# Products of the first chunk by input tile, its weights over a second DMA queue, and the first norm's inverse with tokens across partitions

## The edit

Weights 0 to 7 and the gate weights are loaded by ScalarE's queue instead of SyncE's, and the identity follows the fifth input tile. While the input tiles of the first chunk arrive, TensorE computes products 0, 1 and 2 in the order of `FIRST_ORDER`; product 3 goes to PSUM bank 3, which the sum of squares of the next chunk then waits for. Low parts of weights 0 to 7 are all made on VectorE (before, GpSimd made 2, 4 and 5), one after an input tile, and the gate weights are split in two halves. The first sum of squares is made with tokens across partitions: 4 groups of 105 tokens, one output column each. Root and reciprocal act on 105 x 4 values; VectorE puts them on diagonals, a matmul with ones spreads them to all partitions, and ScalarE copies them out.

```diff
--- before.py
+++ after.py
@@ -156,11 +156,20 @@
 
 
 POOL_SLOTS = [*range(3, 9), 11, G1 + 1, G1 + 3, G1 + 5, *range(Z0, Z0 + KT, 2), *range(Z1, Z1 + KT, 2)]
-POOL_SPLITS = [j for j in range(NW) if j in (2, 4, 5) or WBLOCKS[j][0] in "Pp" or any(j in lows_in(c) for c in POOL_SLOTS)]
+FIRST_SPLITS = {0: (1,), 2: (2,), 4: (3,), 6: (4,), 7: (5,)}
+SPREAD_AT = 3
+FIRST_LOADS = {0: (5, 6, 7)}
+RI_AFTER, SETUP_AFTER = (5, 7), 3
+POOL_SPLITS = [j for j in range(NW) if WBLOCKS[j][0] in "Pp" or any(j in lows_in(c) for c in POOL_SLOTS)]
 
 
 RING_BANKS, BANK_GATE, BANK_MS, BANK_O = 3, 0, 3, 3
+TOGETHER = RING_BANKS
+FIRST_ORDER = {0: [], 1: [], 2: [(1, 0), (1, 1)], 3: [(1, 2), (1, 3)], 4: [(1, 4)], 5: [(2, 0), (2, 1), (1, 5)],
+               6: [(2, 2), (2, 3), (1, 6)], 7: [(2, 4), (2, 5), (1, 7), (2, 6), (2, 7)]}
 BANK_BUSY, BANK_SPREAD = 5, (4, 6)
+FIRST_GROUPS, BANK_FIRST = 4, 7
+FIRST_ROWS = (OVER + CHUNK) // FIRST_GROUPS
 SPLITS_WAIT = O0 - 4
 WARM_UP = 22
 BANK, BEFORE = [], []
@@ -171,7 +180,7 @@
         _b = 6 + _m % 2
     elif _kind == "g":
         _b, _turn = BANK_GATE, 2
-    elif _kind == "G" and _m % 4 == 0:
+    elif _p == TOGETHER or _kind == "G" and _m % 4 == 0:
         _b = BANK_MS
     else:
         _b = _turn % RING_BANKS
@@ -393,6 +402,8 @@
         RT = sb("inv_rms_t", [len(TOKEN_ROWS)])
         DIAG = sb_at("inv_rms_diag", [len(TOKEN_ROWS), 128], F32, a_spare)
         assert place[0] <= nc.sbuf_usable_end, place[0]
+        FIRST_DIAG = SQ[0:FIRST_ROWS].rearrange("p a b -> p (a b)")[:, 0:SLOT_W].rearrange("p (a b) -> p a b", a=FIRST_GROUPS)
+        FIRST_INV = DEN[0:FIRST_ROWS, 0, 0:FIRST_GROUPS]
         D_FIRST, D_LATER, OLD, OLD_T = (MASKS[:, i, :] for i in range(4))
 
         PSUM = ctx.enter_context(nc.psum_tensor("psum", [128, 8, 512], F32))
@@ -499,6 +510,7 @@
         t_done, pt_ready, pt_old = stage("t_done"), stage("pt_ready"), stage("pt_old")
         o_done, o_read, os_read = stage("o_done"), stage("o_read"), stage("os_read")
         states_done = stage("states_done")
+        first_diag, first_spread, first_inv = stage("first_diag"), stage("first_spread"), stage("first_inv")
         last_square, diag_done, spread = stage("last_square"), stage("diag_done"), stage("spread")
         y_scaled, spread_copied = stage("y_scaled"), stage("spread_copied")
         y_fin, y_fin_pool = stage("y_fin"), stage("y_fin_pool")
@@ -536,14 +548,10 @@
 
             sp.dma_start(VEC[:], A["vec"]).then_inc(vec_in.sem, 16)
             load_x(0, 0)
-            load_weights(0)
             for k in range(1, KT):
                 load_x(0, k)
-            for j in range(1, RING):
-                load_weights(j)
-                if j == 3:
-                    sp.dma_start(WRI_RAW[:, 1], A["w_ri"]).then_inc(ri_in.sem, 16)
-            sp.dma_start(IDN[:], A["ident"]).then_inc(consts_in.sem, 16)
+                if k == KT // 2:
+                    sp.dma_start(IDN[:], A["ident"]).then_inc(consts_in.sem, 16)
             sp.dma_start(CST[:], A["conv_state"]).then_inc(state_in.sem, 16)
             sp.dma_start(HST[:], A["h_state"]).then_inc(state_in.sem, 16)
             for g in range(1, LAST + 1):
@@ -671,9 +679,6 @@
                 nc.gpsimd.memset(t, 0.0).then_inc(memset_done.sem, 1)
             nc.gpsimd.memset(BEFORE_SAMPLE[:], 0.0).then_inc(before_sample.sem, 1)
             nc.gpsimd.memset(EPT[:], EPS).then_inc(memset_done.sem, 1)
-            split_low(2)
-            pool.wait_ge(ri_w_hi.sem, 1)
-            nc.gpsimd.tensor_tensor(WRI[:, 1], WRI_RAW[:, 1], WRI[:, 0].bitcast(F32), ALU.subtract).then_inc(ri_w_lo.sem, 1)
             for s in range(SLOTS):
                 g, m = divmod(s, KT)
                 for t in input_tiles(s):
@@ -684,8 +689,6 @@
                     for k in SQUARES_IN.get(m, ()):
                         if k:
                             add_square("in0", k, g + 1, g + 1)
-                if 0 < s < RING - 3:
-                    split_low(s + 3)
                 if s == KT + 1:
                     pool.wait_ge(state_in.sem, state_in.at(2))
                     pool.wait_ge(before_sample.sem, 1)
@@ -785,6 +788,10 @@
 
             def root(n):
                 act.wait_ge(ms_done.sem, ms_done.at(n + 1))
+                if n == 0:
+                    nc.scalar.activation(FIRST_INV, PSUM[0:FIRST_ROWS, BANK_MS, 0:FIRST_GROUPS], ACT.Sqrt, scale=1.0 / D,
+                                         bias=EPT[0:FIRST_ROWS, 0:1]).then_inc(root_done.sem, 1)
+                    return
                 w = norm_width(n)
                 nc.scalar.activation(inv_rms(n), PSUM[:, BANK_MS, 0:w], ACT.Sqrt, scale=1.0 / D,
                                      bias=EPT[:, 0:1]).then_inc(root_done.sem, 1)
@@ -916,29 +923,49 @@
                         gate_tanh(G1 + t, 2 * KT + t, "y1")
 
 
+            def load_weights(j):
+
+                nc.scalar.dma_start(w_raw(j), A["w_big"][j]).then_inc(w_arrived(j)[0].sem, 16)
+
+            def split_ri_high(i):
+                act.wait_ge(ri_in.sem, ri_in.at(1))
+                nc.scalar.activation(WRI[:, 0, i * KT:(i + 1) * KT], WRI_RAW[:, 1, i * KT:(i + 1) * KT],
+                                     ACT.Copy).then_inc(ri_w_hi.sem, 1)
+
+            for j in range(3):
+                load_weights(j)
             act.wait_ge(dve_setup.sem, 2)
             nc.scalar.activation(SP[:, 1, :], SP[:, 0, :], ACT.Exp, scale=-1.0).then_inc(act_setup.sem, 1)
             act.wait_ge(dve_setup.sem, 3)
             act.wait_ge(memset_done.sem, MEMSETS)
             act.wait_ge(vec_in.sem, 16)
+            load_weights(3)
+            nc.scalar.dma_start(WRI_RAW[:, 1], A["w_ri"]).then_inc(ri_in.sem, 16)
+            load_weights(4)
+            split_high(0)
             for k in range(KT):
                 x_high(0, k)
+                for j in FIRST_LOADS.get(k, ()):
+                    load_weights(j)
                 if k == 0:
-                    split_high(0)
+                    split_high(1)
                 x_square(0, k)
-            split_high(1)
+                if k:
+                    for j in FIRST_SPLITS.get(k, ()):
+                        split_high(j)
+                if k in RI_AFTER:
+                    split_ri_high(RI_AFTER.index(k))
+                if k == SETUP_AFTER:
+                    nc.scalar.activation(NM[:, 0, 0:1], EPT[:, 0:1], ACT.Sqrt)
 
             for s in range(SLOTS):
                 g, m = divmod(s, KT)
-                if 0 < s < RING - 3:
-                    split_high(s + 3)
                 if g <= LAST and m == 0:
                     root(g)
                 if s == 0:
-                    split_high(2)
-                    act.wait_ge(ri_in.sem, ri_in.at(1))
-                    nc.scalar.activation(WRI[:, 0], WRI_RAW[:, 1], ACT.Copy).then_inc(ri_w_hi.sem, 1)
-                    split_high(3)
+                    split_high(6)
+                    act.wait_ge(first_spread.sem, 1)
+                    nc.scalar.activation(inv_rms(0), PSUM[:, BANK_FIRST, 0:SLOT_W], ACT.Copy).then_inc(first_inv.sem, 1)
                 runs = root_runs(s)
                 for run in runs[:1]:
                     lru_roots(run)
@@ -950,6 +977,8 @@
                         conv_high(s - 1)
                     if s < WAKE:
                         first_tap(s)
+                    if s == 0:
+                        split_high(7)
                 else:
                     conv_high(s - 1)
                     for run in runs[1:]:
@@ -1061,6 +1090,14 @@
 
             def inverse(n):
                 dve.wait_ge(root_done.sem, root_done.at(n + 1))
+                if n == 0:
+                    dve.wait_ge(consts_in.sem, consts_in.at(1))
+                    link(v.reciprocal(FIRST_INV, FIRST_INV))
+                    v.tensor_tensor(FIRST_DIAG, IDN[0:FIRST_ROWS, 0:FIRST_ROWS].unsqueeze(1).to_broadcast(
+                        [FIRST_ROWS, FIRST_GROUPS, FIRST_ROWS]), FIRST_INV.unsqueeze(2).to_broadcast(
+                        [FIRST_ROWS, FIRST_GROUPS, FIRST_ROWS]), ALU.mult).then_inc(first_diag.sem, 1)
+                    dve.wait_ge(first_inv.sem, 1)
+                    return
                 link(v.reciprocal(inv_rms(n), inv_rms(n)))
 
             def split_low(j):
@@ -1262,18 +1299,26 @@
             z, z2, q = SP[:, 2, :], SP[:, 3, :], SP[:, 4, :]
             setup(v.tensor_tensor(z2, z, z, ALU.mult))
             setup(v.tensor_scalar(q, z2, 1.0 / 17, None, ALU.mult))
+            def split_ri_low(i):
+                dve.wait_ge(ri_w_hi.sem, ri_w_hi.at(i + 1))
+                v.tensor_tensor(WRI[:, 1, i * KT:(i + 1) * KT], WRI_RAW[:, 1, i * KT:(i + 1) * KT],
+                                WRI[:, 0, i * KT:(i + 1) * KT].bitcast(F32), ALU.subtract).then_inc(ri_w_lo.sem, 1)
+
+            split_low(0)
             for k in range(KT):
                 x_low(0, k)
-                if k == 0:
-                    split_low(0)
-            split_low(1)
-            for d in (15, 13, 11, 9, 7, 5, 3):
```

(59 more changed lines are left out.)

## What the kernel has to compute

```python
def _rmsnorm(x, g):
    xf = x.astype(jnp.float32)
    xf = xf * lax.rsqrt(jnp.mean(xf * xf, axis=-1, keepdims=True) + EPS)
    return (xf * g.astype(jnp.float32)).astype(x.dtype)
...
def _mixer_a(u, h0, conv_prev, w_in, cw, cb, wr, br, wi, bi, lam, w_out):
    xg = u @ w_in
    xb, gate = xg[..., :D_RNN], xg[..., D_RNN:]
    xc, conv_new = _causal_conv(xb, conv_prev, cw, cb)
    h, h_last = _rg_lru(xc, h0, wr, br, wi, bi, lam)
    y = (h.astype(u.dtype) * jax.nn.silu(gate)) @ w_out
    return y, h_last, conv_new
```

## Baseline

| | |
|---|---|
| time, median of 3 runs | 541.78 us (540.95 to 577.71) |
| profiled execution, its time | 540.85 us |
| its span on the slowest core, core 7 | 539.1 us (cores: 532.1 to 539.1) |
| TensorE matmuls busy | 507.5 us (94%) |
| VectorE busy | 426.1 us (79%) |
| ScalarE busy | 373.2 us (69%) |
| GpSimd busy | 264.0 us (49%) |
| mean DMA rate | 94 GB/s |

### One profiled run, no edit

How to read it: one execution, slowest core, us unless ns; L and a number is a source line. 1 busy time by engine, 2 the same in 40 slices (tenths; PEclk the granted TensorE clock), 3 DMA queues, 4 the chain that set the end, 5 groups by cost and what they waited for, 6 DMA issues and landing times.

```text
span 539.1 us, 8615 instructions; the slowest of 8 cores (532.1 to 539.1 us)
## 1 busy us (share of the span) xinstructions
PE 507.5 (94%) x3083; PEld 484.8 (90%) x3083; DVE 426.1 (79%) x660; ACT 373.2 (69%) x670; POOL 264.0 (49%) x223
## 2 busy tenths in 40 slices
PE   7679999999999999999998999999999998889993
PEld 6369988999999999999988999999999986789993
DVE  3288999989999999999779976595557889468743
ACT  4467899899888988978987356464355567447631
POOL 0056536644773575359857533333043536745531
PEclk9998999999999999999999999999999999999997
DMA  3598352121124000223232384243346412246104
GB/s 104 151 311 112 43 35 31 49 48 33 31 31 49 12 1 1 80 83 113 84 113 95 101 252 136 99 137 102 133 157 196 143 57 77 81 131 238 41 1 79
DMA packets 22225, 50.83 MB, mean 94 GB/s; under 512 B 4136, under 2 KB 12072, under 8 KB 22056
## 3 DMA queue, kind: packets, MB, share of 16 engines
q1 hardware_dynamic: 22184, 50.30, 34.0%
HBM read 48.67 MB, written 1.62 MB: 93 GB/s over the span
## 4 chain that ended last, share of the span: by engine, by line
DVE 36%; PE 28%; ACT 17%; issue 8%; DMA 4%; POOL 3%; SPq 2%; ACTq 0%; DVEq 0%; POOLq 0%
PE psum L1480 25%; DVE conv_out L1093 9%; DVE root_then_scan L1125 5%; DMA w_raw<-w_big 4%; DVE operand_a L1059 3%; DVE w_split L1070 3%; DVE psum L1104 3%; DVE psum L1076 2%; SPq L528 2%; ACT root_then_scan L836 2%; DVE input_then_h L1125 2%; ACT decay L817 2%; ACT conv_out L799 1%; ACT square L767 1%; ACT L807 1%
## 5 line engine op out<-in xcount | busy, mean ns | idle before, releaser
L1480 PE MATMUL psum<-operand_a,w_split 128*128 128x420 f32 (+4 forms) x1392 | 262.1, 342 | 12.4 <-DVE w_split L1070 6.4
L1480 PEld LDWEIGHTS psum<-operand_a,w_split 128*128 128x128 f32 x1392 | 244.1, 189 | 21.1 <-DVE w_split L1070 7.6
L1480 PE MATMUL psum<-operand_b_hi,w_split 128*128 128x260 f32 (+2 forms) x560 | 120.1, 303 | 1.3 <-DVE gate_half L1138 0.9
L607 POOL TENSOR_TENSOR square_sum<-square_sum,square 128x420 f32<-128x420 f32 (+3 forms) x55 | 61.1, 1111 | 87.2 <-ACT square L767 85.9
L1480 PEld LDWEIGHTS psum<-operand_b_hi,w_split 128*128 128x128 f32 x560 | 92.7, 188 | 3.7 <-issue 3.2
L1480 PE MATMUL psum<-operand_b_lo,w_split 128*128 128x260 f32 (+2 forms) x280 | 84.0, 300 | 0.0
L1093 DVE SCALAR_TENSOR_TENSOR conv_out<-psum,vec,conv_out 128x416 f32<-128x416 f32 (+1 forms) x120 | 76.4, 636 | 8.6 <-ACT conv_out L799 6.9
L753 ACT ACTIVATE w_split<-w_raw 128x1024 fp32r<-128x1024 f32 x68 | 71.2, 1048 | 8.8 <-DMA w_raw<-w_big 8.8
L1070 DVE TENSOR_TENSOR w_split<-w_raw,w_split 128x1024 fp32r<-128x1024 f32 x53 | 74.4, 1408 | 2.7 <-ACT w_split L753 2.7
L623 POOL TENSOR_TENSOR conv_lo<-conv_out,conv_hi 128x416 fp32r<-128x416 f32 (+1 forms) x40 | 43.5, 1087 | 64.8 <-ACT conv_hi L759 64.5
L616 POOL TENSOR_TENSOR input_then_h<-input_then_h,root_then_scan 128x416 f32<-128x416 f32 (+1 forms) x40 | 52.5, 1321 | 16.6 <-ACT root_then_scan L836 16.6
(11 more groups left out here) (174 smaller groups left out, 769.7 us busy)
## 6 DMA issues: line engine op xcount, KB each, us to landing
w_raw<-w_big SPq DMA_DIRECT2D x68, 512.0 KB, 3.3
x_then_resid<-x SPq DMA_DIRECT2D x24, 210.0 KB, 5.4
w_pairs_raw<-w_pairs SPq DMA_DIRECT2D x8, 256.0 KB, 3.3
x_then_resid<-x SPq DMA_DIRECT2D x8, 208.0 KB, 11.7
x_then_resid<-x SPq DMA_DIRECT2D x8, 194.0 KB, 4.2
y_out<-x_then_resid SPq DMA_DIRECT2D x4, 260.0 KB
w_ri_raw<-w_ri SPq DMA_DIRECT2D x1, 1024.0 KB, 13.0
p_raw<-p SPq DMA_DIRECT2D x1, 388.0 KB, 5.8
```

Source lines behind the costliest of these rows:

```text
L607: nc.gpsimd.tensor_tensor(ACC[:, 0:w], ACC[:, 0:w], SQ[:, k % 2, 0:w], ALU.add).then_inc(added[o].sem, 1)
L1480: ins = nc.tensor.matmul(bank(p), w_part(j, part)[:, row + k, :], x, start=(k == 0 and n == 0), stop=(k == nk - 1 and n == 2))
```

## Forecast, written ahead of the run

TensorE was taken to bound the kernel nearly everywhere after its start. From 541.8 us, 8 us of earlier start came off and 1 us for weight traffic and ScalarE went on: 534.8, said as 534.5 us, range 530 to 539.5.

## Measured

The kernel now needs 1.2% more time.

The changed kernel takes 548.15 us (median; 546.77 to 549.48), the kernel before 542.52 us over all its runs beside it. The ratio is 1.0121, with a 95% interval of 1.008 to 1.0162: it is 1.2% slower, where 534.5 us (530 to 539.5) was predicted.

A forecast was written before the change was run, and what follows sets the result against it.

The forecast's parts named there:

- TensorE bounds the kernel after its start: Nearly everywhere after the start TensorE is full (10.00 us of 10 from 50 to 60 us); arriving earlier moves the end equally.
- the weights on the second queue fit in between the input tiles: First chunk: DMA engines 0.33 busy at 89 GB/s leave room for weights; 1 us off for this and ScalarE's load together.
- The way named for no gain: First chunk: 5 MB of weights delay tiles 12 us or more, last tile at 37 us, product 3 no earlier, 543 us.
- ScalarE's slack would only be used up: First chunk: issues, six splits and gate weights beside 1.2 us a tile use up ScalarE's slack of 1.3 us a tile.
- matmuls cost 0.21 us in the first chunk: Products of the first chunk: 24 matmuls of about 0.21 us each, some 5 us a product.
- the first norm's way would get shorter: VectorE's reciprocal, 2.78 us, shrinks to a few columns; first conv input comes near 31 instead of 36.6 us.
- 8 us were to be had: Product 3 starts 9 us earlier, near 32 us; VectorE caps this, giving the fourth tile about 8 us earlier.
- what was said to be left at the last tile: At about 25 to 27 us a quarter of product 1 and half of product 2 are left, about 4 us.

## Looking back

### Why the prediction was wrong

The main cause of the slower kernel is the second DMA queue. With the loads of the first 5 MB of weights moved to it and nothing else changed, the kernel took 553.14 us beside 542.42, ratio 1.0202 (1.0143 to 1.0262); the whole change has 1.0121 (1.008 to 1.0162). So the queue alone is enough for all of the loss. It acts in two ways. The input tiles arrive later: with the queue alone moved, their loads took a median of 14.8 to 18.7 us from issue to landing over the cores, against 6.2 to 11.9. And ScalarE stands in the issue of the weights' loads. The difference of the two ratios, taken on different chips and with overlapping intervals, is 0.8% or about 4 us. It is at most a hint of what the rest gives back, though the traces agree: from the gate products of tile 0 to those of tile 5 the whole change takes 25.8 us, and the kernel before 29.3 to 30.7.

- **That TensorE bounds the kernel after its start, so that a shift there is a shift of the end: right.** The gate products of tile 5, with which the start can be called over, begin at 83.66 us instead of 74.50 on the slowest core, and its span is 8.6 us longer.
- **That the weights on the second queue fit in between the input tiles, at 1 us for them and for ScalarE's fuller schedule together: this step failed.** The last input tile was worked on at 30.9 to 38.6 us over the cores instead of 18.2 to 25.0. On five cores ScalarE waited 7.0 to 12.8 us for tiles; on the other three, the slowest core among them, it waited for none and stood 8.5 to 9.5 us in the issues of its loads instead. The failed step had a cause in how the profile was read: the slowest core alone, with its DMA engines 0.33 busy at 89 GB/s from 10 to 20 us. In the same stretch five of the others had them 0.72 to 0.98 busy, at 186 to 214 GB/s. Core 0 had

```profile
10.00:20.00 10.00, 8.85 (x34) 5.81 (x32) 3.28 (x5) 5.05 (x12) 0.00 (x0) 1.00 0.72 214
20.00:30.00 10.00, 8.46 (x41) 7.65 (x42) 8.44 (x15) 6.89 (x8) 2.87 (x2) 1.00 1.01 323
```

  There was some room on such a core up to 20 us and none after. From 12 to 30 us its queue moved 5.06 MB before, at 282 GB/s. After, both queues together moved less, 4.36 MB at 242 GB/s (packets, MB, share of the engines' time; q1 has the tiles, q10 the weights):

```profile
q10 hardware_dynamic: 749, 3.25, 54.1%
q1 hardware_dynamic: 972, 1.09, 42.4%
```

  The tiles' queue got 1.09 MB through in these 18 us. The order of one queue, tiles first, was what kept the tiles early. In the Trainium skill, the page "DMA: Bandwidth & Descriptors", section "Queues, rings and completion order", has each DMA engine take turns between the queues that have work for it, packet by packet. The trace agrees: 749 and 972 packets, shares of 54.1% and 42.4% of the engines' time, and a second queue that runs beside the first and not behind it.
- **The way named for no gain, tiles held up until the last comes at 37 us and a ScalarE that stands in its queue, was what happened in kind,** with the last tile worked on 6.5 us later than before on the slowest core and up to 20.2 us on the others. Its time, 543 us, was too low, as it had product 3 start no later than before. It started near 49.4 instead of 41.22 us on the slowest core, where the root of the first norm waited 13.0 us for TensorE, at half its clock for most of that time.
- **That ScalarE's slack would only be used up: wrong in size.** On the slowest core it stood 7.75 us (4.30 and 3.45) in the issue of three weights. On that core it is the way in which the queue delayed the start; its tiles landed after a median of 10.9 us, 11.7 before. But it isn't the kernel's main loss: with those three loads issued by SyncE instead, the ratio is still 1.0105 (1.005 to 1.016), since every core then waits for tiles.
- **That matmuls cost 0.21 us in the first chunk: wrong on every core.** The prediction didn't consider the granted clock. It was 0.50 from 16 us up to about 42.9 us on the slowest core, where a product's matmul took about 0.39 us. It fell while TensorE had little to do, 1.66 us of work from 8 to 16 us. Two things went with its staying low. One is the sums with a single output column: with 105 columns seven of eight cores had the full clock from 20 to 24 us, and with one column none. The other is waiting for tiles: with the queue alone moved and sums of full width it was 0.50 from 28 to 44 us on core 0. On the slowest core the low clock did cost time: with the wider sums, in another execution, its root came at 34.66 instead of 47.41 us. But for the kernel neither the wider sums (ratio 1.0153) nor a warm-up that held the clock at 1.00 up to 28 us (ratio 1.0208) won the time back, as other cores wait for their tiles.
- **That the first norm's way would get shorter: right in its pieces.** The reciprocal is 0.18 us instead of 2.78, and from root to the first scaled product it takes 3.1 us (47.41 to 50.51) instead of 7.3 (29.31 to 36.63). But the root came 18 us later, and that outweighs it.
- **That 8 us were to be had: not borne out.** The sum was made on the slowest core, whose gate products start at 44.9 us; six of the others start at 36.4 to 41.1, and all others end 1.9 to 7 us ahead of it, so a gain there alone would soon have met theirs. (Of what was said to be left at the last tile, a quarter of product 1 is by the kernel's order an eighth of it and an eighth of product 0; the 4 us stay.) With only weights 0 to 2 on the second queue the last tile comes at 19.2 to 28.1 us, and the ratio is still 1.006 (1.0024 to 1.0096); the root then waits behind late splits. With those splits moved behind the root, the gate products of tile 5 begin at 73.8 to 75.8 us, against 67.0 to 74.5 before, and the slowest of cores 0 to 3 takes 548.7 us beside 540.6. So no kernel with products by input tile was faster than the kernel before. How much that order can give with all loads in the right place and no late splits stays open.

### What to carry to other kernels

A second DMA queue doesn't add room where the first already keeps the engines full in bursts; it takes away the order in which the data come (on core 0, from 12 to 30 us, 282 GB/s over one queue and 242 over two). Before moving loads, look at the DMA share of every core in that stretch and not of the slowest alone, and put on the second queue only what is needed as early as what it competes with. An engine that computes for the critical path shouldn't issue a row of large loads: ScalarE stood up to 4.30 us in one issue. And the slowest core of one execution can be slow for a reason of its own: here the slowest core never waited for a tile, while five others did.

### What the runs showed of the hardware that was not expected

- TensorE was busy without a gap for 22 us (20.39 to 42.87 us on core 7) and stayed at the 1.2 GHz level, with matmuls of one output column between those of 420. The same instructions with 105 columns brought the clock back to 1.00 within the stretch from 16 to 20 us on that core. Once the clock was up, the one-column sums didn't take it down: it stayed at 1.00 up to 28 us with the longer warm-up, where core 7 has such sums from 18.71 us on, and also over the last two tiles' sums of the change, 0.81 us each instead of 1.44.
- A load of 64 KB issued first on SyncE's queue, at 0.74 us, was there for its reader at 2.66 us before and only at 7.33 us (core 7) with three weights issued on ScalarE's queue at the same moment. Over the cores it was 2.5 to 2.7 us before and 4.7 to 7.4 after.
